# Sample heads stored from the dense results' tile, and a cast that waits for their computation

## Chip, cores and metric

One Trainium2 chip, one core of it. The metric is device time in microseconds (us): the median of three runs of the whole program, which is one inference step of a decoder layer. A profiled execution gives a trace with the time of every instruction and transfer.

## The reference

The layer normalises its inputs, multiplies them with one wide weight matrix, and sends column groups of the result through three mixers: mLSTM (a matrix memory, 4 heads x 256 columns), sparse attention and cross-attention. Their outputs, gated, are put side by side ("mix", 2048 columns), multiplied by `w_out`, normalised and added to the input. This is done for 512 prompt rows and, with state from caches, for 32 sample rows (8 sequences x 4 tokens). What bears on the change is the end of the mLSTM mixer and what follows it:

```
h = num / maximum(abs(den), exp(-m_t))[..., None]
...
mu = mean(h, axis=-1); var = mean(square(h - mu), axis=-1)
h = (h - mu) * rsqrt(var + LN_EPS) * head_norm
h = h * sigmoid(o_pre)
...
mix = concatenate([m_out * silu(m_gate), a_out * silu(a_gate), c_out * silu(c_gate)], axis=-1)
y = x + rms_norm(mix @ w_out, g_post)
```

For the sample rows each head also gives back an updated state matrix `C` (8 sequences x 4 heads of 256 x 256) and vector `n`.

## The kernel before

The program writes out its instructions engine by engine, each queue in program order; semaphores (`wait_ge`, `then_inc`) tie the queues together. TensorE multiplies and transposes, VectorE and ScalarE do elementwise work, GpSimd (POOL) computes low parts of weights, SyncE (SP) and ScalarE's queue issue the DMAs.

Dense products run as weight tiles of 512 columns, in 8 chunks of 256 weight rows. For precision each operand is split in a high part and a low part: ScalarE casts the high part, another engine subtracts it from the original to get the low part, and three products are summed. For weights `scalar_hi` (L398 to L404) waits for the buffer, issues the load of the chunk two further on (`scalar_load`, L393) and casts; `gpsimd_lo` (L408) subtracts. Four raw buffers `w_raw` take the loaded chunks in turn. The last four weight tiles (numbers `N_Y0` to `N_END`) are those of `w_out`; here this is called the output product. The matmuls of its 512 prompt rows are on L457 to L459, those of the sample rows on L445 and L446.

The stage ahead of the output product is the mLSTM of the sample rows. It loops over 32 pairs of head and sequence. For each pair VectorE updates a state matrix (L2315) and SP stores it to the output `s_C` (`sync_state_out`, L2101). After the eighth sequence of a head, `normalise_head` (L1936 to L1954) on VectorE divides and normalises the 32 x 256 outputs of that head and writes them, gated, to columns of `s_nat`, an area of 32 partitions inside the buffer that the profile calls `between`; its last instruction (L1954) counts up `hs_out`. Then VectorE updates `n` (L2325, counting up `sn_copied`) in `n_in8`, which lies in the fourth raw weight buffer, `w_raw[3]`.

After the last head SP runs `sync_states_end`: it waits for `sn_copied`, stores `n` (L2114), waits for `hs_out`, and stores the 32 x 1024 sample heads to the scratch tensor `mix_sample` in DRAM (L2116). Both transfers count up `sn_out`, which stands at 32 when both have landed. `sync_y_in` then waits for `sn_out` and loads all 2048 columns of `mix_sample` back as 32 rows (L222); after that it loads the residual rows (L2362). The other rows of the mix, four units of 128 prompt rows, are loaded a little earlier from the scratch tensor `mix_prompt` (L222, called from `sync_y_early`).

The five units of rows (four of the prompt, one of the sample) are turned and split for the output product in 20 groups of four 128-column blocks. TensorE transposes a group into one of six PSUM banks (`tensor_turn`, L297), ScalarE casts it to `x_hi` (`scalar_take_hi`, L315), VectorE subtracts to get `x_lo` (`vector_take_lo`, L327). With six banks TensorE can be six groups ahead of VectorE (L291). Before the first of these casts ScalarE waits for `sn_out` to reach 32, since `x_hi` occupies the area in which `s_nat` lies, and `s_nat` must not be overwritten before its store has read it. TensorE's first matmul of the output product waits until all 20 groups are subtracted.

`z_tile` holds dense results on their way out. In this stage its front is free; in the output product ScalarE writes squares to its first 512 columns and VectorE uses the second and third 512.

Of the kernel before, what the change touches and what calls it, by code (L numbers as in the profile page):

```python
# [4 lines left out]
def hybrid_decoder_step(nc, I, C, O):  # L5
# [9 lines left out]
    R = NB * NQ  # L15
    KT = D // P
    MT = S // P
    H = I["state_mlstm_C"].shape[2]
    MD = I["state_mlstm_C"].shape[3]
    MW = H * MD  # L20
# [50 lines left out]
    with ctx:  # L71
# [13 lines left out]
        mix_s = scratch("mix_sample", [R, D])  # L85
# [216 lines left out]
        def scalar_take_hi(act, u):  # L302
            n = unit_rows[u]
            if u == NU_NORM:
                act.wait_ge(chunk_used, CH * N_Y0)
                act.wait_ge(sn_out, 32)
            for j in range(NGRP):
                g = NGRP * u + j
                if u < NU_NORM:
                    src = turned[:, g % 2, 0:TG * n].rearrange("p (k r) -> p k r", k=TG)  # L310
                    act.wait_ge(row_scaled, g + 1)
                else:
                    src = turn_bank(u, g)[:, 0:TG * n].rearrange("p (k r) -> p k r", k=TG)
                    act.wait_ge(rows_turned, g + 1)
                nc.scalar.copy(unit_dest(u, j * TG, TG)[0], src).then_inc(hi_taken, 1)  # L315
                if j == NGRP - 1 and u < NU_NORM:
                    scalar_square(act, u)
                yield
# [76 lines left out]
        def scalar_hi(act, n, c, w=TN):  # L395
            j = CH * n + c
            if not (isinstance(n, int) and j < 2):
                act.wait_ge(chunk_used, j - 1)  # L398
            if isinstance(n, int) and n == N_Y0 and c == 1:
                for i in range(NCR):  # L400
                    act.wait_ge(cst_out[i], 16 * len(range(i, HB, NCR)))
            scalar_load(act, n, c + 2)
            act.wait_ge(w_loaded[c % RAWS], 16 * (CH // RAWS * n + c // RAWS + 1))
            nc.scalar.copy(w_hi[:, c % 2, :, 0:w], w_raw[:, c % RAWS, :, 0:w]).then_inc(chunk_hi, 1)  # L404
# [1063 lines left out]
        zt_free = z_tile[:, :, :].rearrange("p m n -> p (m n)")  # L1468

        def part(flat, off, shape):  # L1470
            n = 1
            for v in shape:
                n *= v
            names = "abc"[:len(shape)]
            return flat[:, off:off + n].rearrange(f"p ({' '.join(names)}) -> p {' '.join(names)}",
                                                  **dict(zip(names, shape)))
# [526 lines left out]
        rows_of = lambda v, n: v[0:n]  # L2003
# [9 lines left out]
        p_ws = rows_of(part(xh_free, XT + MD + 2 * H * R, [H, R]), R)  # L2013
        assert XT + MD + 3 * H * R + H * NB <= KT * (S + 2 * R)
        s_low = rows_of(part(zt_free, 0, [5 * MW // 2]), R)
        x_ext = part(zt_free, 0, [KT, NB, XW])
        cv_s = part(zt_free, 896, [KT, NB, NQ])
        cv_t = part(zt_free, 1408, [KT, NB, NQ])
# [91 lines left out]
                    sync_state_in(sp, p + NCR - 1)  # L2110

        def sync_states_end(sp):
            sp.wait_ge(sn_copied, H)
            sp.dma_start(O["s_n"][0], n_in8).then_inc(sn_out, 16)  # L2114
            sp.wait_ge(hs_out, H)
            sp.dma_start(mix_s[:, 0:MW], s_nat[:, 3 * MW:4 * MW]).then_inc(sn_out, 16)  # L2116

        def vector_mlstm_s_prep(dve):
            half = 5 * MW // 2
# [180 lines left out]
        def vector_mlstm_s(dve):  # L2300
            def mask_keys(p):
                h, b = p // NB, p % NB
                if p >= 2:
                    dve.wait_ge(u_done, p - 1)
                nc.vector.tensor_scalar(k_mask[:, p % 2, :], k_stack[:, h * MD:(h + 1) * MD].bitcast(F32), batch_4[:, b:b + 1], None,
                                        ALU.mult).then_inc(k_masked, 1)

            mask_keys(0)
            for p in range(HB):
                h, b = p // NB, p % NB  # L2310
                if p + 1 < HB:
                    mask_keys(p + 1)
                dve.wait_ge(u_done, p + 1)
                dve.wait_ge(ctt, p + 1)
                nc.vector.scalar_tensor_tensor(out=c_in[p % NCR], in0=c_in[p % NCR],  # L2315
                                               scalar=decay[:, p:p + 1],
                                               in1=S_UPD[:, :].rearrange("p (e d) -> p e d", e=2),
                                               op0=ALU.mult, op1=ALU.add).then_inc(upd_done, 1)
                if b == NB - 1:
                    dve.wait_ge(inter_done, p + 1)  # L2320
                    cols = slice(h * MD, (h + 1) * MD)
                    normalise_head(dve, S_OUT, R, c_e[0:R, MT, h:h + 1], s_nat[:, 3 * MW:4 * MW][:, cols],
                                   s_nat[:, 4 * MW:5 * MW][:, cols], hs_done, h)
                    dve.wait_ge(sn_done, h + 1)
                    nc.vector.scalar_tensor_tensor(out=n_in8[:, h, :], in0=n_in8[:, h, :], scalar=aT8[:, h:h + 1],  # L2325
                                                   in1=S_UPD[0:NB, 0:MD], op0=ALU.mult, op1=ALU.add).then_inc(sn_copied, 1)
                yield
# [426 lines left out]
```

## Time and profile before

| | |
|---|---|
| median of 3 runs | 1693.8 us (1693.52 to 1695.03) |
| profiled execution, its own time | 1701.46 us |
| span of its trace | 1699.8 us |
| TensorE matmuls busy | 1546.3 us, 91% of the span |
| VectorE, ScalarE, GpSimd busy | 44%, 32%, 40% of the span |

The profiled execution is one run, 7.7 us longer than the median; durations below come from it. A busy share is an average over stages: what a change is worth is read in the stage that it touches, from the chain of waits and from the engines' instructions in order of time.

### The profile page before, as it was taken

What the parts mean: (1) busy time and instruction counts of PE and PEld (TensorE: products, weight loads), DVE (VectorE), ACT (ScalarE), POOL (GpSimd) and SP (SyncE); (2) the same over time, 40 slices, a digit from 0 to 9 for tenths busy, and PEclk for the clock granted to TensorE, in tenths of its full rate; (3) what the DMA queues carried; (4) which work ended last, traced back from release to release, by engine and by line L of the source; (5) the groups of instructions that cost most, each with busy time, mean ns of one, the idle gap of its engine ahead of it and who ended that gap; (6) DMA issues with size and microseconds to landing.
All of it is one profiled execution on the core that took longest, in us unless ns stands there. A gap on an engine that the chain in (4) does not pass through costs nothing.

```text
span 1699.8 us, 20964 instructions
## 1 busy us (share of the span) xinstructions
PE 1546.3 (91%) x7694; PEld 1160.7 (68%) x7694; DVE 740.7 (44%) x1502; ACT 541.9 (32%) x859; POOL 680.0 (40%) x446
## 2 busy tenths in 40 slices
PE   6899999999999999999899999999746887699994
PEld 4677776577789878677667776777524545577773
DVE  6600010069810165686457637833117777410224
ACT  5622222312222243323143243243413543321221
POOL 2655542123433566676555455613201111133341
PEclk8999999999999999999999999999956888899997
DMA  6545541223323677776545474423761564722222
GB/s 212 174 117 146 148 140 50 65 64 113 115 86 100 202 215 235 218 221 189 188 127 172 120 225 142 146 93 106 262 168 46 180 198 156 281 87 83 78 86 105
DMA packets 137822, 249.08 MB, mean 147 GB/s; under 512 B 26526, under 2 KB 59410, under 8 KB 134446
## 3 DMA queue, kind: packets, MB, share of 16 engines
q10 hardware_dynamic: 66928, 122.86, 23.2%
q1 hardware_dynamic: 54162, 73.09, 13.4%
q0 software_dynamic: 16640, 51.92, 10.6%
q8 instruction: 57, 0.93, 0.2%
q14 instruction: 35, 0.28, 0.0%
HBM read 204.15 MB, written 43.66 MB: 146 GB/s over the span
## 4 chain that ended last, share of the span: by engine, by line
PE 76%; DVE 10%; DMA 5%; ACT 4%; issue 2%; POOL 1%; ACTq 1%; SPq 1%; DVEq 0%; POOLq 0%
PE acc L457 15%; PE acc L459 15%; PE acc L458 15%; PE acc L445 4%; PE acc L446 4%; PE acc L453 3%; PE acc L455 3%; PE acc L454 3%; PE ps_a L1312 1%; POOL w_lo L408 1%; ACT z_tile L500 1%; PE ps_c L1156 1%; PE ps_c L1393 1%; PE ps_a L1840 1%; PE acc L2251 1%
## 5 line engine op out<-in xcount | busy, mean ns | idle before, releaser
L408 POOL TENSOR_TENSOR w_lo<-w_raw,w_hi 128x1024 fp32r<-128x1024 f32 (+1 forms) x200 | 468.9, 2344 | 749.0 <-ACT w_hi L404 748.7
L457 PE MATMUL acc<-w_hi,x_hi 128*128 128x512 f32 (+1 forms) x1216 | 473.7, 390 | 3.7 <-POOL w_lo L408 1.9
L459 PE MATMUL acc<-w_hi,x_lo 128*128 128x512 f32 (+1 forms) x1216 | 464.5, 382 | 0.0
L458 PE MATMUL acc<-w_lo,x_hi 128*128 128x512 f32 (+1 forms) x1216 | 463.9, 381 | 0.0
L404 ACT CAST w_hi<-w_raw 128x1024 fp32r<-128x1024 f32 (+1 forms) x200 | 204.3, 1021 | 722.4 <-PE acc L446 679.6
L457 PEld LDWEIGHTS acc<-w_hi,x_hi 128*128 128x128 f32 x1216 | 229.5, 189 | 68.8 <-issue 19.3
L459 PEld LDWEIGHTS acc<-w_hi,x_lo 128*128 128x128 f32 x1216 | 229.1, 188 | 45.0
L458 PEld LDWEIGHTS acc<-w_lo,x_hi 128*128 128x128 f32 x1216 | 229.3, 189 | 41.9 <-issue 0.7
L445 PE MATMUL acc<-w_hi,x_hi 128*64 128x512 f32 (+1 forms) x368 | 142.1, 387 | 0.0
L446 PE MATMUL acc<-w_lo,x_hi 128*64 128x512 f32 (+1 forms) x368 | 141.4, 385 | 0.0
L453 PE MATMUL acc<-x_hi,w_hi 128*128 128x512 f32 x256 | 105.6, 413 | 0.0
L455 PE MATMUL acc<-x_lo,w_hi 128*128 128x512 f32 x256 | 100.4, 392 | 0.0
L454 PE MATMUL acc<-x_hi,w_lo 128*128 128x512 f32 x256 | 100.2, 392 | 0.0
L2393 DVE TENSOR_TENSOR arena<-arena (+1 forms) x16 | 14.0, 888 | 175.3 <-ACT arena L490 175.3
L1031 POOL DMA_INDIRECT arena<-in_cache_attn_k,keep x64 | 68.2, 1065 | 19.6 <-issue 19.6
L1031 POOL DMA_INDIRECT arena<-in_cache_attn_v,keep x64 | 65.9, 1030 | 14.5 <-issue 10.8
L446 PEld LDWEIGHTS acc<-w_lo,x_hi 128*64 128x64 f32 x368 | 49.7, 135 | 31.8 <-issue 0.8
L721 DVE COPY head_rows<-ps_c 128x512 f32<-128x512 f32 x1 | 0.7, 691 | 153.0 <-PE ps_b L711 153.0
L445 PEld LDWEIGHTS acc<-w_hi,x_hi 128*64 128x64 f32 x368 | 49.7, 135 | 23.8 <-issue 0.4
L500 ACT ACTIVATE z_tile<-acc,small 128x512 f32<-128x512 f32 (+3 forms) x79 | 52.5, 665 | 36.5 <-PE acc L459 21.0
L453 PEld LDWEIGHTS acc<-x_hi,w_hi 128*128 128x128 f32 x256 | 48.3, 189 | 21.3 <-issue 12.4
L1056 DVE TENSOR_TENSOR arena<-arena 128x1024 f32<-128x1024 f32 x32 | 44.4, 1389 | 36.8 <-DMA arena<-in_cache_attn_k,keep 33.6
(498 smaller groups left out, 1971.1 us busy)
## 6 DMA issues: line engine op xcount, KB each, us to landing
w_raw<-in_w_in ACTq DMA_DIRECT2D x136, 512.0 KB, 3.8
w_raw<-in_w_out ACTq DMA_DIRECT2D x32, 512.0 KB, 3.6
z_prompt<-z_tile ACTq DMA_DIRECT2D x52, 256.0 KB, 2.7
arena<-z_prompt SPq DMA_DIRECT2D x4, 2088.0 KB, 11.1
w_raw<-in_w_mem_kv ACTq DMA_DIRECT2D x16, 512.0 KB, 4.2
arena<-q_sample POOLq DMA_DIRECT2D x32, 256.0 KB, 4.1
w_raw<-in_w_in ACTq DMA_DIRECT2D x16, 300.0 KB, 3.0
x_in<-in_x_prompt SPq DMA_DIRECT2D x4, 1024.0 KB, 5.2
```

Of the source, the lines that this page charges most:

```text
L404: nc.scalar.copy(w_hi[:, c % 2, :, 0:w], w_raw[:, c % RAWS, :, 0:w]).then_inc(chunk_hi, 1)
L408: nc.gpsimd.tensor_tensor(out=w_lo[:, c % 2, :, 0:w], in0=w_raw[:, c % RAWS, :, 0:w], in1=w_hi[:, c % 2, :, 0:w].bitcast(F32), op=ALU.subt ...
L445: nc.tensor.matmul(acc[m][0:2 * R, 0:w], xs, wh, start=first, stop=False)
L446: last = nc.tensor.matmul(acc[m][0:2 * R, 0:w], xs, wl, start=False, stop=end)
L453: nc.tensor.matmul(acc[m][:, :], wh, xh, start=first, stop=False)
L454: nc.tensor.matmul(acc[m][:, :], wl, xh, start=False, stop=False)
L455: last = nc.tensor.matmul(acc[m][:, :], wh, xl, start=False, stop=end)
L457: nc.tensor.matmul(acc[m][:, 0:w], xh, wh, start=first, stop=False)
L458: nc.tensor.matmul(acc[m][:, 0:w], xh, wl, start=False, stop=False)
L459: last = nc.tensor.matmul(acc[m][:, 0:w], xl, wh, start=False, stop=end)
L500: nc.scalar.activation(z_tile[0:rows, m, 0:w], acc[m][0:rows, 0:w], ACT.Copy, scale=rstd(NU_MEM + m, rows)).then_inc(acc_read, 1)
L1031: pool.indirect_dma_start(out=got_v[s][:, c, :], out_offset=None, in_=v_rows if values else k_rows, in_offset=bass.IndirectOffsetOnAxis(ap ...
```

## The change

`normalise_head` now gets `o_m` as the place of its outputs, 32 partitions x 1024 columns at the front of `z_tile`, and no longer columns of `s_nat`. SP stores the sample heads from there, ahead of `n`. ScalarE's first cast of mixed rows waits for `hs_out` and `sn_copied`, counted up by VectorE's instructions, where it waited for `sn_out`. The wait for `sn_out` stands now in `scalar_hi`, at the second weight chunk of the first output tile, just ahead of the load that fills `w_raw[3]`.

```diff
@@ scalar_take_hi
             if u == NU_NORM:
                 act.wait_ge(chunk_used, CH * N_Y0)
-                act.wait_ge(sn_out, 32)
+                act.wait_ge(hs_out, H)
+                act.wait_ge(sn_copied, H)
@@ scalar_hi
             if isinstance(n, int) and n == N_Y0 and c == 1:
+                act.wait_ge(sn_out, 32)
                 for i in range(NCR):
                     act.wait_ge(cst_out[i], 16 * len(range(i, HB, NCR)))
             scalar_load(act, n, c + 2)
@@ buffers
         s_low = rows_of(part(zt_free, 0, [5 * MW // 2]), R)
+        o_m = rows_of(part(zt_free, 0, [MW]), R)
@@ sync_states_end
+            sp.wait_ge(hs_out, H)
+            sp.dma_start(mix_s[:, 0:MW], o_m).then_inc(sn_out, 16)
             sp.wait_ge(sn_copied, H)
             sp.dma_start(O["s_n"][0], n_in8).then_inc(sn_out, 16)
-            sp.wait_ge(hs_out, H)
-            sp.dma_start(mix_s[:, 0:MW], s_nat[:, 3 * MW:4 * MW]).then_inc(sn_out, 16)
@@ vector_mlstm_s
-                    normalise_head(dve, S_OUT, R, c_e[0:R, MT, h:h + 1], s_nat[:, 3 * MW:4 * MW][:, cols],
+                    normalise_head(dve, S_OUT, R, c_e[0:R, MT, h:h + 1], o_m[:, cols],
                                    s_nat[:, 4 * MW:5 * MW][:, cols], hs_done, h)
```

SP's queue at the end of the sample stage, before: four state stores, `n`, the sample heads, the load of the mixed sample rows and the first load of residual rows (`z_tile`, `w_raw`, `between`, `arena` and `mem_kv` are buffers on the chip, the other names tensors in DRAM).

```order
L2101 DMA out_s_C<-between 128x2x256 [waits upd_done] x4
L2114 DMA out_s_n<-w_raw 8x1024 [waits sn_copied]
L2116 DMA mix_sample<-between 32x1024 [waits hs_out]
L222 DMA arena<-mix_sample 32x2048 [waits conv_out,sn_out]
L2362 DMA arena<-in_x_prompt 128x2048 [waits cst_out4,cst_out5,cst_out3,cst_out6,cst_out2,cst_out7,cst_out1,cst_out0]
```

The same place after the change:

```order
L2104 DMA out_s_C<-between 128x2x256 [waits upd_done] x4
L2117 DMA mix_sample<-z_tile 32x1024 [waits hs_out]
L2119 DMA out_s_n<-w_raw 8x1024 [waits sn_copied]
L222 DMA arena<-mix_sample 32x2048 [waits conv_out,sn_out]
L2365 DMA arena<-in_x_prompt 128x2048 [waits cst_out4,cst_out5,cst_out3,cst_out6,cst_out2,cst_out7,cst_out1,cst_out0]
```

The two stores have changed places, the sample heads leave from `z_tile`, and the load behind them waits for both as before.

ScalarE's queue at the first cast of mixed rows, before (`acc` and `ps_c` are PSUM banks; L1959 is the last head's square root):

```order
L2294 COPY z_tile<-acc 128x2x256 [waits inter_done,ctt]
L2295 COPY z_tile<-z_tile 128x2
L1959 ACTIVATE keep_m<-keep_m 32x1 [waits var_m]
L315 CAST x_hi<-acc 128x4x128 [waits rows_turned,sn_out,chunk_used]
L315 CAST x_hi<-ps_c 128x4x128 [waits rows_turned]
```

and after:

```order
L2297 COPY z_tile<-acc 128x2x256 [waits inter_done,ctt]
L2298 COPY z_tile<-z_tile 128x2
L1961 ACTIVATE keep_m<-keep_m 32x1 [waits var_m]
L316 CAST x_hi<-acc 128x4x128 [waits sn_copied,rows_turned,hs_out,chunk_used]
L316 CAST x_hi<-ps_c 128x4x128 [waits rows_turned]
```

The cast has the same neighbours; of what it waits for, the transfer's `sn_out` has given way to the two counts of VectorE.

ScalarE's queue where the sample rows' casts end and the output product's second weight chunk begins, before:

```order
L315 CAST x_hi<-acc 128x4x32 [waits rows_turned] x3
L315 CAST x_hi<-ps_c 128x4x32 [waits rows_turned]
L393 DMA w_raw<-in_w_out 128x2x512 [waits cst_out4,cst_out3,cst_out5,cst_out2,cst_out6,cst_out1,cst_out7,cst_out0,chunk_used]
L404 CAST w_hi<-w_raw 128x1024 [waits w_loaded1]
```

and after:

```order
L316 CAST x_hi<-acc 128x4x32 [waits rows_turned] x3
L316 CAST x_hi<-ps_c 128x4x32 [waits rows_turned]
L394 DMA w_raw<-in_w_out 128x2x512 [waits cst_out3,cst_out4,cst_out2,cst_out5,cst_out1,cst_out6,cst_out0,cst_out7,sn_out,chunk_used]
L406 CAST w_hi<-w_raw 128x1024 [waits w_loaded1]
```

Here the issue of the weight load has got `sn_out` beside the state stores' counts (`cst_out`), which it had.

## Rows read from the trace of the kernel before

**Rows 1.** The page: busy time of each engine, share of the span, instructions.

```profile
PE 1546.3 (91%) x7694; PEld 1160.7 (68%) x7694; DVE 740.7 (44%) x1502; ACT 541.9 (32%) x859; POOL 680.0 (40%) x446
```

**Rows 2.** Chain of waits in order of time, 1453 to 1474 us: start us, us, what.

```profile
1453.86 1.98 SPq L2101
1455.88 0.86 SPq L2114
1456.79 5.68 DMA mix_sample<-between
...
1472.11 1.60 issue
1473.71 0.47 PE acc L457
```

**Rows 3.** VectorE, 1453 to 1474 us: start us, us, instruction, [idle before, releaser].

```profile
1453.89 0.46 DVE L2325 SCALAR_TENSOR_TENSOR w_raw<-w_raw,keep_m,acc 8x256 f32<-8x256 f32 x1
1463.16 0.69 DVE L327 TENSOR_TENSOR x_lo<-acc,x_hi 128x512 fp32r<-128x512 f32 x1 [8.81 <-ACT x_hi L315]
...
1472.74 0.67 DVE L327 TENSOR_TENSOR x_hi<-acc,x_hi 128x128 fp32r<-128x128 f32 x3
1473.33 0.28 DVE L327 TENSOR_TENSOR x_hi<-ps_c,x_hi 128x128 fp32r<-128x128 f32 x1
```

**Rows 4.** ScalarE in order of time, 1462 to 1488 us.

```profile
1462.54 0.58 ACT L315 CAST x_hi<-acc 128x512 fp32r<-128x512 f32 x1 [10.24 <-DMA mix_sample<-between]
...
1472.15 0.27 ACT L315 CAST x_hi<-ps_c 128x128 fp32r<-128x128 f32 x1
...
1480.83 1.05 ACT L404 CAST w_hi<-w_raw 128x1024 fp32r<-128x1024 f32 x1 [6.57 <-PE acc L446]
...
1487.19 1.05 ACT L404 CAST w_hi<-w_raw 128x1024 fp32r<-128x1024 f32 x1 [5.31 <-PE acc L446]
```

**Rows 5.** Landing of the load of the sample rows from scratch, issued at 1462.49.

```profile
DMA to landing us min/median/max: 3.1/3.1/3.1
```

**Rows 6.** TensorE in order of time, 1463 to 1473 us.

```profile
1463.90 1.11 PE L297 MATMUL acc<-ident,arena 128*128 128x128 f32 x4 [10.60 <-DVE x_lo L327]
...
1465.66 1.06 PE L297 MATMUL ps_a<-ident,arena 128*128 128x128 f32 x4
1466.52 1.06 PE L297 MATMUL ps_b<-ident,arena 128*128 128x128 f32 x4
...
1469.79 0.60 PE L297 MATMUL ps_a<-ident,arena 128*128 128x128 f32 x4
1470.23 0.60 PE L297 MATMUL ps_b<-ident,arena 128*128 128x128 f32 x4
1470.76 0.93 PE L297 MATMUL acc<-ident,arena 32*128 32x32 f32 x12
1471.68 0.43 PE L297 MATMUL ps_c<-ident,arena 32*128 32x32 f32 x4
```

**Rows 7.** TensorE after two shorter idle stretches.

```profile
1217.90 0.66 PE L1558 MATMUL ps_a<-ident,between 128*128 128x128 f32 x4 [2.91 <-DMA between<-in_cache_mem_k]
...
1314.60 3.08 PE L1863 MATMUL acc<-arena 128*1 128x256 f32 x8 [3.81 <-DVE between L1915]
```

**Rows 8.** Stretches: us, busy (count): PE PEld DVE ACT POOL, PEclk, DMA share, GB/s.

```profile
1311.00:1314.00 3.00, 0.00 (x0) 0.00 (x0) 2.79 (x12) 0.00 (x0) 0.00 (x0) 1.00 0.00 0
1314.00:1317.00 3.00, 2.40 (x7) 0.76 (x8) 2.63 (x12) 0.36 (x2) 0.00 (x0) 0.69 0.00 0
...
1459.00:1460.00 1.00, 0.00 (x0) 0.00 (x0) 0.00 (x0) 0.00 (x0) 0.00 (x0) 0.50 1.12 400
...
1468.00:1469.00 1.00, 1.00 (x8) 1.00 (x7) 1.00 (x3) 0.73 (x2) 0.00 (x0) 0.63 0.98 401
```

**Rows 9.** Landings of the four loads of mixed prompt rows, issued 1440.17 to 1441.5.

```profile
DMA to landing us min/median/max: 5.9/9.0/12.0
```

**Rows 10.** DMA issues, 1440 to 1480 us: count, KB each, median us to landing.

```profile
w_raw<-in_w_out ACTq DMA_DIRECT2D x1, 512.0 KB, 8.6
```

## The prediction

> **What bounds the kernel now.** I read the page first. TensorE is busy for 91% of the span [rows 1], so a stage away from its long matmul stretches can pay only where TensorE stands still. The chain of waits in order of time shows such a place between the sample stage and the output product [rows 2]: SP issues its last state store (1453.86, 1.98 us), the store of `n` (1455.88, 0.86 us) and that of the sample heads (1456.79), and the chain then lies for 5.68 us on that last transfer, to about 1462.5. From there it runs through casts, subtractions and transposes to the first matmul of the output product at 1473.71.
>
> The engines in order of time say who stands still. VectorE finishes the last head's `n` at 1453.89 + 0.46 = 1454.35 and is then idle for 8.81 us [rows 3]. ScalarE's first cast of mixed rows starts at 1462.54, after 10.24 us idle, released by the store of the sample heads [rows 4]. TensorE had filled its six banks and waits 10.60 us for VectorE [rows 6]. So all three engines wait for one transfer, although the work that they have next, the 16 groups of prompt rows, needs none of its data.
>
> Once released, VectorE sets the pace: its 16 prompt subtractions run without a gap from 1463.16 to 1472.74, 0.60 us each, the four of the sample rows then end at 1473.33 + 0.28 = 1473.61, and TensorE starts 0.10 us later [rows 2, 3].
>
> **The change, part by part.**
>
> *ScalarE's first cast* waits for VectorE's counts, complete at 1454.35. With a handoff of some 0.05 us it starts near 1454.4, and not at 1462.54: 8.1 us earlier. It has everything else: the last of the four prompt loads, issued by 1441.5, took the longest landing of 12.0 us, so it is there by 1453.5 [rows 9]. VectorE follows a cast's start by 0.62 us (1462.54 to 1463.16) and needs 9.58 us for 16 groups, so the prompt rows are done near 1464.6. These instructions now run while the queue still moves state stores. I charge nothing for it, since in the slice at 1468, with the DMA engines 0.98 busy, VectorE was busy throughout and kept that pace [rows 3, 8].
>
> *The sample rows* do not gain these 8.1 us. SP loads them only when both stores have landed. The two stores change places: the heads leave at 1455.88 and `n` behind them, 0.9 us later for it. The bytes ahead of them, the wait on both and SP's earlier release are the same, because SP is held by its own state store until 1455.84, long after `hs_out`. I therefore leave the landing at 1462.5; were the heads' earlier issue all that counted it would be 1455.88 + 5.68 = 1461.6, and if the issue of `n`, 0.86 us, came on top at the worst, 1463.4. Then come the load, 3.1 us [rows 5], to 1465.6; 0.1 us to start TensorE; 16 transposes of the sample rows, from 1470.76 to 1472.11 in the row, 1.35 us [rows 6]; the last cast, 0.27 us, and the last subtraction, 0.28 us [rows 3, 4], with two handoffs of 0.04 us; and 0.10 us to the first matmul. The sum is 1467.8, against 1473.71 before: **5.9 us gained**. Of the 8.1 us, 2.2 turn into a new wait: VectorE is done with the prompt rows at 1464.6, the sample rows are late next.
>
> *The clock* takes some of it back. TensorE's last prompt group needs the tenth subtraction, near 1461.0, and is turned by 1461.5; the sample rows come at 1465.7. That is an idle stretch of some 4.2 us where before there was one of 10.6 us followed by 8 us of transposes. Two other stretches bound it [rows 7, 8]: after 2.91 us idle the next four transposes take 0.66 us, near the 0.60 of the full clock and not the 1.06 of the lower one [rows 6]; after 3.81 us idle the granted clock, still 1.00 in the stretch at 1311, drops to 0.69 in the next one, so it fell to its lower level, 1.2 instead of 2.4 GHz. The latter is nearest, so I count on a fall. At the lower level a group of transposes takes 0.86 us (1465.66 to 1466.52) instead of 0.44 (1469.79 to 1470.23), so about double [rows 6]. After work resumed at 1463.90 the clock came back within the slice at 1468 (0.63 granted there), some 4.8 us later [rows 8]. Resumed at 1465.7, it would be back near 1470.5, leaving 2.7 us of the output product at the lower level, a loss of 1.35 us. With the sample transposes doubled as well (another 1.35 us, and 1.4 us at the lower level left over, worth 0.7) it is 2.05 us. If it does not fall the loss is 0. I take **1.0 us**, half of the larger; nothing makes this term a gain, as the output product began at the full clock before.
>
> *The wait for `sn_out` in `scalar_hi`* costs nothing. Behind it stand the load into `w_raw[3]` and the second chunk's cast, and for that cast GpSimd and TensorE wait. But the sample rows' load starts only at `sn_out` = 32, and ScalarE has cast these rows just before, so the count is there. If it were not, the price would begin only where the second chunk is late: TensorE needs it one chunk after its start, 6.36 us by the casts at 1480.83 and 1487.19, which each wait for a chunk to be used up [rows 4].
>
> *Writing the heads to `z_tile`* keeps VectorE's instructions in number and shape. I count nothing.
>
> **Sum.** 5.9 - 1.0 = 4.9 us. The profiled execution took 1701.46 us, so such an execution would take 1696.6. Its span holds all of the terms; what lies outside stays. It stands 7.7 us above the median of the runs shown, and I carry the difference over to the median: 1693.8 - 4.9 = **1688.9 us**, 0.29% less. About 0.2%, 3.4 us, is what a measurement of this kernel can tell from no change.
>
> A row against a rule: the trace charges 5.68 us for the store of the sample heads after its issue, and some 8.1 us of wait in all [rows 2, 3]. The Trainium skill, "DMA: Bandwidth & Descriptors", section "Anatomy of one DMA — SWDGE (gpsimd) path", has about 2.0 us plus the bytes at 436 GB/s for one DMA. For 128 KB that makes an estimated 2.3 us, and the sum by it would be a gain of 2.3 us, 1691.5. The trace does not agree for this place: here the store stands behind state stores in its queue.
>
> **The rivals.**
>
> *All of the 8.1 us.* If the stores landed 2 us or more earlier than the load now needs, the sample rows would be ready with the prompt rows and nothing would be late: 1693.8 - 8.1 = 1685.7. For it speaks that the heads are now issued first. Against it: both stores must land, and the queue ahead is unchanged. 0.05.
>
> *A cold start.* The light sample transposes do not bring the clock back, it counts from the first full matmul: 4.8 us at the lower level lose 2.4, the transposes 1.35, together 3.75. The gain is 2.15, the time 1691.6, no change by the bound. For it: 32 columns per transpose is little work, the 3.81 us row. Against it: before, the clock came back during transposes, and part of the 4.8 us is then already over. 0.12. The Trainium skill, "TensorE: Matmul & The Clock Gate", section "HAM oscillation — how this bites in real kernels", tells this as a rule: a wait for a DMA between batches of matmuls can put the array back to half rate, so the next batch starts cold. By that rule it would be this rival; the 3.81 us stretch agrees that the clock falls.
>
> *No queue in unprofiled runs.* Profiling makes an execution 7.7 us longer; were it the transfers, the store would land bare. The nearest bare transfer is the load, 3.1 us. Issued at VectorE's 1454.0 it would land at 1457.1, the wait removed would be 2.7 us, and the time 1691.1, no change by the bound. Against it: in the stretch at 1459 the DMA engines are 1.12 busy at 400 GB/s [rows 8], which is traffic and not an effect of the profile. 0.05.
>
> *Nothing is released.* The casts start early but the first matmul waits for something else at the old time: 1693.8. Landed prompt loads and a loaded first weight chunk speak against it. 0.03.
>
> *Slower, by the weight loads.* The residual rows' loads start at 1463 as before, but the output product starts 5.9 us earlier into them, and its fourth weight chunk, issued behind the last sample cast near 1467.7, must share the queue. It is needed two chunks after the start, at 1467.8 + 2 x 6.36 = 1480.5: 12.8 us after its issue. It took 8.6 us [rows 10]. Beyond 12.8 us it costs one to one; 12.0 us, the longest landing in rows 9, still costs nothing. For slower by over 0.2% it must take 12.8 + 4.9 + 3.4 = 21.1 us, which gives 1697.2. 0.04, with whatever else the shift may collide with.
>
> **How the numbers follow.** The forecast, with its clock term anywhere from 0 to 2.05 us (1687.9 to 1690.0), has 0.71. Faster is the forecast and the first rival, 0.76; same is the cold start, the missing queue and no release, 0.20; slower is the last, 0.04. The range takes in the clock term's bounds, the landing's (0.9 us to either side), the cold start at its upper end, and stays above the first rival: 1686.6 to 1691.8.
>
> **What would show it.** ScalarE's first cast near 1454.4 on this scale, released by VectorE; VectorE's 16 prompt subtractions gapless, then idle for about 1 to 2 us; that wait ended by TensorE's sample transposes, and theirs by the load from `mix_sample`, issued near 1462.5; the first matmul of the output product some 13.4 us after the last update of `n`, where it was 19.4; a granted clock of 0.50 for some of the first 3 us of it. No wait ahead of the load into `w_raw[3]`. It would be wrong if the store landed at another time, if VectorE's pace slowed beside the stores, or if the weight chunks stalled.

## The result, and the profile after

Over 22 runs each, the changed kernel takes 1692.26 us (median; 1686.34 to 1695.65) and the kernel before 1694.95 us (1692.58 to 1698.42). The ratio is 0.9983, with a 95% interval of 0.9975 to 0.9991: 2.9 us faster, between 1.5 and 4.2. That is faster, by less than the 4.9 us (0.29%) that were forecast, and 1692.26 lies above the range's upper end of 1691.8. Of the 3.4 us between 1688.9 and 1692.26, 1.15 are the median of before itself, which was 1693.8 in three runs and is 1694.95 in 22; the rest, 2.2, is gain that did not come. The 0.46 us beyond the range are less than that shift of the start, so the upper end was missed partly by chance; the missing 2 us of gain are not chance, as 4.9 lies above the interval. Two executions of the runs below, 2237 us of the kernel before and 2779 us of direct, were in a slow state and are left out of the ratios.

The profiled execution of the changed kernel took 1693.29 us. The page, as in [rows 1]:

```profile
span 1691.6 us, 20966 instructions
...
PE 1543.9 (91%) x7694; PEld 1159.0 (69%) x7694; DVE 738.0 (44%) x1502; ACT 542.0 (32%) x859; POOL 680.3 (40%) x446
```

Its span is 8.2 us shorter than before's, which is not the gain: the part ahead of the last update of `n` is 4.5 us shorter here, by chance (see before_again). The stage has to be read from that update on. The chain of waits in order of time, answering to [rows 2]:

```profile
1451.17 0.80 SPq L2117
1452.01 5.79 DMA out_s_n<-w_raw
1457.81 3.08 DMA arena<-mix_sample
1460.93 1.32 PE acc L297 x12
1462.25 0.43 PE ps_c L297 x4
1462.68 0.73 issue
1463.41 0.77 PE acc L459
```

The prompt rows have left the chain. It runs now over the landing of the stores, the load of the sample rows, their transposes, and the first matmul (L459 is the old L457). ScalarE and VectorE in order of time, answering to [rows 3, 4]:

```profile
1450.02 0.58 ACT L316 CAST x_hi<-acc 128x512 fp32r<-128x512 f32 x1 [2.22 <-DVE w_raw L2328]
...
1472.67 1.05 ACT L406 CAST w_hi<-w_raw 128x1024 fp32r<-128x1024 f32 x1 [7.83 <-PE acc L448]
```

```profile
1449.40 0.46 DVE L2328 SCALAR_TENSOR_TENSOR w_raw<-w_raw,keep_m,acc 8x256 f32<-8x256 f32 x1
1450.64 0.69 DVE L328 TENSOR_TENSOR x_lo<-acc,x_hi 128x512 fp32r<-128x512 f32 x1 [0.78 <-ACT x_hi L316]
...
1459.62 0.68 DVE L328 TENSOR_TENSOR x_lo<-ps_b,x_hi 128x512 fp32r<-128x512 f32 x1
1461.73 1.15 DVE L328 TENSOR_TENSOR x_hi<-acc,x_hi 128x128 fp32r<-128x128 f32 x3 [1.44 <-ACT x_hi L316]
1463.01 0.29 DVE L328 TENSOR_TENSOR x_hi<-ps_c,x_hi 128x128 fp32r<-128x128 f32 x1
```

The first cast follows the update of `n` (end 1449.86) by 0.16 us and not by 8.19; VectorE does the 16 prompt groups in 9.66 us, and then idles 1.44 us for the sample rows. The first matmul comes at 1463.41 - 1449.86 = 13.55 us after the update, 19.36 us before. TensorE, answering to [rows 6], and the stretches, as in [rows 8]:

```profile
1451.39 1.11 PE L297 MATMUL acc<-ident,arena 128*128 128x128 f32 x4 [2.57 <-DVE x_lo L328]
...
1460.93 1.32 PE L297 MATMUL acc<-ident,arena 32*128 32x32 f32 x12 [3.51 <-DMA arena<-mix_sample]
...
1463.41 0.77 PE L459 MATMUL acc<-w_hi,x_hi 128*128 128x512 f32 x1 [0.73 <-issue]
1463.97 0.63 PE L460 MATMUL acc<-w_lo,x_hi 128*128 128x512 f32 x1
```

```profile
1460.00:1461.00 1.00, 0.07 (x1) 0.07 (x2) 0.29 (x1) 0.00 (x0) 0.00 (x0) 1.00 0.76 254
1461.00:1462.00 1.00, 1.00 (x12) 1.00 (x12) 0.27 (x1) 0.40 (x2) 0.00 (x0) 0.60 0.99 410
...
1467.00:1468.00 1.00, 1.00 (x4) 0.81 (x3) 0.00 (x0) 0.00 (x0) 0.28 (x1) 0.50 1.03 311
1468.00:1469.00 1.00, 1.00 (x6) 0.83 (x5) 0.00 (x0) 0.00 (x0) 0.00 (x0) 0.99 0.92 305
```

Here is the rest. The granted clock is still 1.00 in the slice in which the sample transposes begin, falls while they run (0.60 at 1461), and stays at 0.50, 1.2 GHz, until 1468. Most of the sample transposes and 4.6 us of the output product run at the lower clock; a matmul lasts 0.63 us in the rows, and 0.39 when the clock is back. Before, the same 16 transposes and 1.60 us idle stood ahead of the product [rows 2, 6], and the clock stayed up:

```profile
1472.00:1473.00 1.00, 0.11 (x2) 0.00 (x0) 1.00 (x4) 0.41 (x3) 0.00 (x0) 1.00 0.13 49
1473.00:1474.00 1.00, 0.29 (x1) 0.30 (x2) 0.67 (x5) 0.79 (x1) 0.00 (x0) 1.00 0.80 156
```

ScalarE's cast of the third weight chunk, which waits until the first is used up, tells the price of the lower clock: it comes 1472.67 - 1463.41 = 9.26 us after the first matmul, where it came 1480.83 - 1473.71 = 7.12 us after it [rows 2, 4]. So 5.81 us are gained up to the first matmul and 2.14 given back. From the update to the end of the span the kernel takes 1691.6 - 1449.86 = 241.7 us, against 1699.8 - 1454.35 = 245.4 [rows 3]: 3.7 us.

### The profile page after: what moved, and what is told of

Its sections match the earlier page's. It is cut to its first block, busy times and chain, and to the rows that moved or that the text cites. A ratio compares the mean times of both kernels' runs of the same rounds, so it can differ in the third digit from the quotient of the medians.

```text
span 1691.6 us, 20966 instructions
## 1 busy us (share of the span) xinstructions
PE 1543.9 (91%) x7694; PEld 1159.0 (69%) x7694; DVE 738.0 (44%) x1502; ACT 542.0 (32%) x859; POOL 680.3 (40%) x446
## 3 DMA queue, kind: packets, MB, share of 16 engines
q1 hardware_dynamic: 54162, 73.09, 13.4%
## 4 chain that ended last, share of the span: by engine, by line
PE 77%; DVE 9%; DMA 5%; ACT 4%; issue 2%; POOL 1%; ACTq 1%; SPq 1%; DVEq 0%; POOLq 0%
PE acc L459 15%; PE acc L461 15%; PE acc L460 15%; PE acc L447 4%; PE acc L448 4%; PE acc L455 3%; PE acc L457 3%; PE acc L456 3%; POOL w_lo L410 1%; PE ps_a L1314 1%; PE ps_a L1842 1%; ACT z_tile L502 1%; PE ps_c L1395 1%; PE ps_c L1158 1%; PE ps_a L1383 1%
## 5 line engine op out<-in xcount | busy, mean ns | idle before, releaser
L459 PE MATMUL acc<-w_hi,x_hi 128*128 128x512 f32 (+1 forms) x1216 | 473.8, 390 | 2.8 <-POOL w_lo L410 1.9
L459 PEld LDWEIGHTS acc<-w_hi,x_hi 128*128 128x128 f32 x1216 | 229.5, 189 | 68.0 <-issue 18.4
L457 PE MATMUL acc<-x_lo,w_hi 128*128 128x512 f32 x256 | 100.2, 391 | 0.0
L1058 DVE TENSOR_TENSOR arena<-arena 128x1024 f32<-128x1024 f32 x32 | 41.0, 1282 | 35.1 <-DMA arena<-in_cache_attn_k,keep 28.8
```

The source lines that it names most:

```text
L457: last = nc.tensor.matmul(acc[m][:, :], wh, xl, start=False, stop=end)
L459: nc.tensor.matmul(acc[m][:, 0:w], xh, wh, start=first, stop=False)
```

## The experiments

Two theories at first. **A**: the missing gain is the lower clock at the start of the output product. **B**: the earlier start is lost in the output product for another reason, such as its loads. Further rivals stand in the expectations. In the table, "first cast", "first matmul" (of the output product) and "end of span" are times from the end of the last update of `n`, worked out as above from one trace of each kernel; "third cast" is the time from the first matmul to the cast of the third weight chunk. All times are us; the ratio is to the kernel before, run beside it, with its interval. before_again and order_back were executed once and have no ratio.

| kernel | first cast | first matmul | third cast | end of span | ratio |
|---|---|---|---|---|---|
| before | 8.19 | 19.36 | 7.12 | 245.4 | 1 |
| before_again | 8.40 | 19.77 | 7.07 | 245.8 | |
| move_only | 8.54 | 19.72 | 7.11 | 245.8 | 0.9993 (0.9982 to 1.0004) |
| changed | 0.16 | 13.55 | 9.26 | 241.7 | 0.9983 (0.9975 to 0.9991) |
| again | 0.17 | 14.45 | 8.66 | 242.1 | 0.9978 (0.9963 to 0.9993) |
| order_back | 0.17 | 14.43 | 8.86 | 242.2 | |
| warm14 | 0.17 | 13.73 | 8.71 | 241.3 | 0.9970 (0.9954 to 0.9986) |
| warm_both | 0.17 | 14.66 | 7.08 | 240.7 | 0.9977 (0.9965 to 0.9989) |
| direct | 0.17 | 11.33 | 8.62 | 238.9 | 0.9972 (0.9958 to 0.9987) |
| direct_warm | 0.16 | 12.74 | 7.67 | 239.4 | 0.9965 (0.9952 to 0.9978) |
| direct_even | 0.17 | 11.80 | 7.09 | 237.8 | 0.9959 (0.9940 to 0.9979) |
| late_post | 0.17 | 11.34 | 8.69 | 239.0 | 0.9963 (0.9946 to 0.9979) |

The intervals of the ratios are 1.4 to 3.3 us to either side and overlap among the kernels with the new wait, so the times alone order none of these. The stage of their traces does: the end comes 219.0 us, within 0.1, after the sum of first matmul and third cast in all twelve.

**again**: the changed kernel unaltered.

> The changed kernel once more, as the yardstick for the others on this chip. Theory A: the stage gains 5.8 us up to the first matmul of the output product, and gives about 2.2 us back because the first weight chunk starts at the lower clock (8.6 us from the first matmul to the second chunk instead of 6.5). So 2 to 4 us under the kernel before, ratio about 0.998; in the trace the first matmul of the output product 13.4 us (13.2 to 13.7) after the end of the last update of n, and the first chunk 8 us or more. Rival B: the missing gain has nothing to do with the clock and the first profile caught a chance; then this trace shows a first chunk of 6.5 us and the time is still only 2 to 4 us under the kernel before.

Slow start again, 8.66 us to the third cast. The first matmul came 0.9 us later than in the first trace; 0.64 of it is the sample rows' load, issued 8.59 us after the update and not 7.95. End of span 242.1: 3.4 us better than before, and the ratio, 0.9978, agrees. Rival B's condition, a first chunk at full pace, was not met.

**move_only**: the wait put back, the rest as changed.

```diff
             if u == NU_NORM:
                 act.wait_ge(chunk_used, CH * N_Y0)
-                act.wait_ge(hs_out, H)
-                act.wait_ge(sn_copied, H)
+                act.wait_ge(sn_out, 32)
```

> The change with one part undone: ScalarE's first cast of mixed rows waits for the landed stores again; the place of the heads in the dense results' tile and the order of the stores stay as changed. Theory A: all of the gain is in that wait, so this equals the kernel before, ratio 0.9995 to 1.0005, with the first matmul 19.0 to 19.4 us after the last update of n. Rival C: the heads' earlier store or their new place is worth something by itself; then up to 0.9 us less, 0.9995.

ScalarE's first cast is back behind the landing:

```profile
1462.66 0.59 ACT L315 CAST x_hi<-acc 128x512 fp32r<-128x512 f32 x1 [10.60 <-DMA out_s_n<-w_raw]
```

The stage is that of the kernel before, 245.8 us to the end, and the ratio holds 1. The first matmul came at 19.72, above the 19.0 to 19.4 that were expected; before_again's 19.77 shows that this is spread. So the heads' place and the order of the stores are worth nothing that shows by themselves, and the gain is in the wait.

**order_back**: the stores in their old order.

```diff
         def sync_states_end(sp):
-            sp.wait_ge(hs_out, H)
-            sp.dma_start(mix_s[:, 0:MW], o_m).then_inc(sn_out, 16)
             sp.wait_ge(sn_copied, H)
             sp.dma_start(O["s_n"][0], n_in8).then_inc(sn_out, 16)
+            sp.wait_ge(hs_out, H)
+            sp.dma_start(mix_s[:, 0:MW], o_m).then_inc(sn_out, 16)
```

> The changed kernel with the two stores in their old order, n ahead of the sample heads. Theory A: the load of the sample rows waits for both, and the queue ahead of them sets when they land; so it is issued 7.9 to 8.6 us after the last update of n, as in the changed kernel's two traces (7.95 and 8.59 us) and the one before (8.14 us). Rival C: the order is worth something: then 0.9 us later, 8.9 us or more.

The load of the sample rows was issued at 1456.09, 8.23 us after the update, inside the expected 7.9 to 8.6 and between the changed kernel's two traces, 7.95 and 8.59. The 0.9 us of rival C did not appear.

**before_again**: the kernel before, unaltered.

> The kernel before once more, to see how far one execution differs from another. The stage: first cast 8.2 us after the last update of n, first matmul 19.4 us, third chunk's cast 7.1 us after it, end of the span 245.4 us, each within 0.5 us. The part ahead of the last update of n, 1454 us in the first trace and in move_only's and 1449.5 to 1450.5 us in the four others: if this is chance, it lies anywhere between; if the changed wait reaches back, it is 1454 again.

The stage repeats within 0.5 us. The part ahead of the last update of `n` took 1447.9 us, where it took 1454.35 in the first trace; over the twelve traces it lies between 1446.0 (direct_warm) and 1454.4 (direct_even). So it is chance, and a single trace's span says nothing about a change of 3 us; the stage, which repeats, does.

**warm14**: TensorE kept at work ahead of the wait for the sample rows, by matmuls whose results are not used.

```diff
         def tensor_turn(pe, u):
             n = unit_rows[u]
+            if u == NU_ALL - 1:
+                pe.wait_ge(chunk_lo, CH * N_Y0 + 1)
+                pe.wait_ge(ct_copied, HB)
+                for i in range(14):
+                    nc.tensor.matmul(acc[3][:, :], w_hi[:, 0, i % KC, 0:P], w_hi[:, 0, i % KC, :], start=True, stop=True)
             pe.wait_ge(*rows_signal(u))
```

> The changed kernel with 14 matmuls of 128 x 512 added on TensorE between the last prompt transposes and the wait for the sample rows, into a bank that is free there; their results are not used. At the full clock they take 14 x 0.23 = 3.2 us of an idle stretch of 3.5 to 4 us. Theory A: TensorE does not fall to the lower clock, the sample transposes take 1.35 us instead of 1.75 and the first chunk 6.5 us instead of 8.6, so 2.2 to 2.6 us under the changed kernel, some 5.5 us under the kernel before, ratio about 0.9967. Rival B: the clock is not what is missing; the time stays at the changed kernel's, ratio about 0.998.

TensorE in order of time:

```profile
1456.79 3.46 PE L285 MATMUL acc<-w_hi 128*128 128x512 f32 x14
1461.28 0.93 PE L302 MATMUL acc<-ident,arena 32*128 32x32 f32 x12 [1.03 <-DMA arena<-mix_sample]
...
1463.19 0.47 PE L464 MATMUL acc<-w_hi,x_hi 128*128 128x512 f32 x1 [0.73 <-issue]
...
1463.72 0.52 PE L466 MATMUL acc<-w_hi,x_lo 128*128 128x512 f32 x1
1464.04 0.63 PE L464 MATMUL acc<-w_hi,x_hi 128*128 128x512 f32 x1
```

The long idle stretch is filled and the sample transposes run at the full clock (0.93 us for 12, before 0.93 as well [rows 6]). Yet the output product has the full clock for less than three matmuls and then the lower one: 0.63 us each from 1464.04 on. The expected 6.5 us of the first chunk did not come, nor the 2.2 us. The ratio, 0.9970, lies near the 0.9967 that was expected, but by luck: its interval takes in the other theory's 0.998 as well, and the stage ended only 0.4 to 0.8 us earlier than in the changed kernel. Theory A in its first form, that the long idle stretch alone brings the clock down, fell. What remained ahead of the fall were 1.03 us idle, the light transposes and 0.73 us idle.

**warm_both**: the same, with one such matmul behind each of the first three groups of sample transposes and three behind the last.

```diff
                 last.then_inc(rows_turned, 1)
+                if u == NU_ALL - 1:
+                    if j == 0:
+                        pe.wait_ge(chunk_lo, CH * N_Y0 + 1)
+                        pe.wait_ge(ct_copied, HB)
+                    for i in range((1, 1, 1, 3)[j]):
+                        nc.tensor.matmul(acc[3][:, :], w_hi[:, 0, i % KC, 0:P], w_hi[:, 0, i % KC, :], start=True, stop=True)
             yield
```

> The changed kernel with matmuls added on TensorE, their results not used, in both idle stretches: 14 ahead of the wait for the sample rows as in warm14, and one behind each of the first three groups of sample transposes and three behind the last. In warm14 the clock held through the sample transposes and fell 0.6 us into the output product, after 1.03 us idle, 1.2 us of light transposes and 0.73 us idle. Theory A: with this second stretch filled it does not fall, ScalarE's cast of the third weight chunk comes 7.1 us after the first matmul, as before the change, and not 8.6 to 9.3 us, and the end of the span 239.8 to 240.4 us after the last update of n (241.4 in warm14, 241.8 and 242.1 in the changed kernel, 245.4 before). Against the kernel before: 5 to 5.5 us, ratio about 0.9968. Rival D: the lower clock at the start of the output product comes from the product's own start, whatever went ahead; then it starts slow again and this is no better than warm14.

The stretches show no fall once the sample rows have come:

```profile
1462.00:1463.00 1.00, 1.00 (x9) 0.67 (x7) 0.29 (x1) 0.31 (x2) 0.00 (x0) 1.00 1.02 393
...
1464.00:1465.00 1.00, 1.00 (x7) 0.81 (x7) 0.46 (x2) 0.28 (x2) 0.00 (x0) 1.00 1.00 401
...
1467.00:1468.00 1.00, 1.00 (x6) 0.84 (x5) 0.00 (x0) 0.00 (x0) 1.00 (x1) 1.00 0.84 221
```

The third cast comes 7.08 us after the first matmul, as before the change. That speaks for A against D: the product is the same, and with other work ahead of it it starts at pace, as it does in the three traces with the old wait. The end of the span, 240.7 us, is 0.3 us above what was expected, since the matmuls among the transposes take time: from the first sample transpose (1461.70) to the first matmul (14.66 us after the update) it is 3.54 us, and 2.48 in the changed kernel. The clock is thus worth 1.6 to 2.2 us here (8.66 to 9.26, less 7.08), and the filling costs part of that again. The measured ratio, 0.9977, shows no gain over the changed kernel; the stage alone does.

**direct**: no round trip. The sample heads' 8 blocks of 128 columns are transposed from `o_m` itself; the other columns of `mix_sample` are loaded with the prompt rows.

```diff
@@ tensor_turn
             pe.wait_ge(*rows_signal(u))
+            if u == NU_ALL - 1:
+                pe.wait_ge(hs_out, H)
...
-                    last = nc.tensor.transpose(bank[:, i * n:(i + 1) * n], rows_buffer(u)[0:n, k * P:(k + 1) * P],
+                    rows = o_m if u == NU_ALL - 1 and k * P < MW else rows_buffer(u)[0:n, :]
+                    last = nc.tensor.transpose(bank[:, i * n:(i + 1) * n], rows[:, k * P:(k + 1) * P],
@@ sync_states_end
-            sp.wait_ge(hs_out, H)
-            sp.dma_start(mix_s[:, 0:MW], o_m).then_inc(sn_out, 16)
@@ sync_y_early
             sync_rows(sp, NU_NORM, NU_NORM + MT)
+            sp.wait_ge(conv_out, 16 * (2 * (CK - 1) + 2))
+            sp.dma_start(mix_rows[MT][:, MW:D], mix_s[:, MW:D]).then_inc(mix_in[MT][0], 16)
@@ sync_y_in
-            sp.wait_ge(sn_out, 32)
-            sp.wait_ge(conv_out, 16 * (2 * (CK - 1) + 2))
-            sync_rows(sp, NU_NORM + MT, NU_ALL)
```

("..." marks lines left out. The wait in `scalar_hi` is for 16, as one transfer is left.)

> The sample heads are transposed straight from the tile to which VectorE writes them; they are not stored to the scratch tensor and not loaded back, and the other columns of the sample rows are loaded early, with the prompt rows. Theory A: what is late next in the changed kernel is this round trip. Without it TensorE turns the sample rows right behind the prompt rows, VectorE's 20 subtractions run without a gap, the first matmul of the output product comes 11.3 us after the last update of n (13.4 in the changed kernel, 19.4 before), and since TensorE is never idle for more than about 3 us after the casts begin, the first chunk takes 6.5 us. So 7 to 8 us under the kernel before, ratio about 0.9955. If the clock falls all the same: 5.5 to 6 us under, 0.9966. Rival B: the gain of an earlier start is lost in the output product, whatever its reason; then this is no more than 1 us better than the changed kernel, 0.9975.

```profile
1457.91 0.94 PE L300 MATMUL acc<-ident,z_tile 32*128 32x32 f32 x8
1459.02 0.43 PE L300 MATMUL acc<-ident,arena 32*128 32x32 f32 x4 [0.17 <-DVE x_lo L331]
1459.62 0.43 PE L300 MATMUL ps_c<-ident,arena 32*128 32x32 f32 x4 [0.17 <-DVE x_lo L331]
1461.64 0.77 PE L462 MATMUL acc<-w_hi,x_hi 128*128 128x512 f32 x1 [1.60 <-issue]
```

```profile
1461.00:1462.00 1.00, 0.36 (x1) 0.39 (x2) 0.60 (x4) 0.81 (x1) 0.00 (x0) 0.76 0.94 385
1462.00:1463.00 1.00, 1.00 (x3) 0.78 (x3) 0.00 (x0) 0.23 (x1) 0.69 (x1) 0.50 1.05 442
```

The first matmul comes at 11.33 us, as expected: what was late next in the changed kernel is the round trip, 2.2 to 3.1 us of it. But the product starts at the lower clock once more (0.77 us for its first matmul, third cast 8.62), although TensorE is now idle for 1.60 us at most between the last prompt transposes and the product. So the end is 238.9 us, 6.5 to 6.9 better than before's 245.4 and 245.8 and not the full 8; the branch "if the clock falls all the same" forecast 5.5 to 6.

**direct_warm** and **direct_even**: direct, with added matmuls among the sample transposes as in warm_both, (1, 1, 1, 6) behind the four groups in the one, (2, 2, 2, 3) in the other, whose diff this is.

```diff
                 last.then_inc(rows_turned, 1)
+                if u == NU_ALL - 1:
+                    if j == 0:
+                        pe.wait_ge(chunk_lo, CH * N_Y0 + 1)
+                        pe.wait_ge(ct_copied, HB)
+                    for i in range((2, 2, 2, 3)[j]):
+                        nc.tensor.matmul(acc[3][:, :], w_hi[:, 0, i % KC, 0:P], w_hi[:, 0, i % KC, :], start=True, stop=True)
```

> The kernel without the sample heads' round trip (direct), with matmuls added whose results are not used: one behind each of the first three groups of sample transposes and six behind the last, which fill the 1.6 us idle ahead of the output product. Theory A: first matmul 11.3 us after the last update of n as in direct, the third chunk's cast 7.1 us after it and not 8.6, the span's end 237.3 to 237.8 us after the update of n (238.9 in direct). Against the kernel before: 7.5 to 8 us, ratio about 0.9953. Rival D: it starts at the lower clock all the same, 238.9 us, 0.9962.

> The kernel without the sample heads' round trip, with the added matmuls (results not used) spread more evenly: two behind each of the first three groups of sample transposes, three behind the last. In direct_warm one behind each group did not hold the clock: it fell 10.64 us after the last update of n, the six behind the last group then ran at the lower clock and pushed the first matmul from 11.3 to 12.7 us. Theory A: with more matmul work among the transposes the clock holds, the first matmul comes 11.3 to 11.6 us after the update of n, the third weight chunk's cast 7.1 us after it, the span's end 237.3 to 237.8 us after the update of n (245.4 to 245.8 before). Against the kernel before 7.5 to 8 us, ratio about 0.9955. If the clock falls again: 238.9 to 239.4 us, 0.9963.

In direct_warm the clock fell 0.3 us into the last six, which took 2.65 us (an estimated 1.5 at the full clock, from the 14 in 3.46 us of warm14) and pushed the first matmul to 12.74. Its stage ends 0.5 us later than direct's, and neither of the two forecasts, 11.3 us or the third cast at 7.1, came. With two behind each group, in one trace, the clock held. TensorE in direct_even:

```profile
1465.01 0.43 PE L300 MATMUL ps_c<-ident,arena 32*128 32x32 f32 x4
1465.37 0.96 PE L308 MATMUL acc<-w_hi 128*128 128x512 f32 x3
1466.17 0.47 PE L468 MATMUL acc<-w_hi,x_hi 128*128 128x512 f32 x1
1466.47 0.39 PE L469 MATMUL acc<-w_lo,x_hi 128*128 128x512 f32 x1
```

First matmul at 11.80, 0.2 us later than expected, third cast at 7.09, end 237.8 us: 7.6 to 8.0 us better than the two traces of before, and 3.9 to 4.3 than the two of the changed kernel. It is the shortest stage of all. Its ratio, 0.9959 (0.9940 to 0.9979), beats the kernel before; against the changed kernel's 0.9983 (0.9975 to 0.9991) the intervals still touch.

**late_post**: the changed kernel, with one 1 MB load taken out from ahead of the stores.

```diff
             sync_rows(sp, NU_NORM, NU_NORM + MT)
-            sp.dma_start(g_post, I["norm_post"][0:1, :].broadcast_to([P, D])).then_inc(gp_in, 16)
@@ sync_y_in, behind the residual rows' loads
+            sp.dma_start(g_post, I["norm_post"][0:1, :].broadcast_to([P, D])).then_inc(gp_in, 16)
```

> The changed kernel with one 1 MB load, that of the output norm's weights for 128 rows, moved from ahead of the last head's state stores to behind the residual rows' loads. Theory E: what stands ahead of the sample heads' store in SP's queue sets when it lands. 1 MB at the 390 GB/s of that stretch is 2.7 us, so the load of the sample rows is issued some 5.3 to 6 us after the last update of n and not 7.8 to 8.6, and the first matmul of the output product 2 to 2.5 us earlier, 11.3 to 12 us after it. Against the changed kernel 2 us less, more if the shorter idle stretch leaves the clock up. Rival F: the landing takes its 6 us after the issue whatever stands ahead; then nothing moves, 13.5 to 14.5 us.

SP in order of time:

```profile
1447.64 0.72 SPq L2117 DMA_DIRECT2D mix_sample<-z_tile  x1
...
1453.68 0.31 SPq L222 DMA_DIRECT2D arena<-mix_sample  x1
```

The load of the sample rows is issued 1453.68 - 1448.00 = 5.68 us after the update, 2.3 to 2.9 us earlier than in the changed kernel, and the first matmul comes at 11.34. So what stands ahead in the queue moves the load, and rival F's outcome, that nothing moves, is out. But the start is at the lower clock here too (8.69), so the end is 239.0 us. From the store's issue to the load's it is still 6.04 us (6.64 and 6.62 in the changed kernel's two traces): most of what was saved lies ahead of the issue, in SP being free earlier, and F's premise, that the landing takes its 6 us after the issue, comes out nearly right.

## Why the prediction missed

*The release.* Right. ScalarE's first cast follows VectorE by 0.16 us where 0.05 was put, VectorE's pace beside the state stores is unchanged, the prompt rows end at 10.44 us after the update (10.3 forecast).

*The new wait.* Right in kind and short in size by 0.1 to 1.1 us: the chain runs over the sample rows' landing, load and transposes, the first matmul was put at 13.4 us after the update and came at 13.55, 14.45 (again) and 14.43 (order_back). The landing, left at its place with 0.9 us to either side, moved by 0.6 us between traces; the sample transposes took 1.75 us (1460.93 to 1462.68), 1.91 in the two others, and not 1.35.

*The wait in `scalar_hi`*, the heads' new place and the order of the stores: nothing, as put (move_only, order_back; no wait on the load stands in the chain).

*The clock.* This step failed. That the clock would fall was right; the term was too small. It was put at 1.0 us, between bounds of 0 and 2.05, and measured 2.14 us in the output product and 0.40 in the sample transposes, 2.5 in all (again 1.54 and 0.56, order_back 1.74 and 0.56). The prediction counted the clock's return from the start of these transposes, 4.8 us, so that at most 2.7 us of the product were left at the lower clock. In the first trace it came back 7.1 us after that start, at 1468, and 4.6 us of the product ran at the lower clock. The ground for the fall, the length of the idle stretch, does not hold either. In direct the clock fell with no idle stretch over 1.60 us between the last prompt transposes and the product. And in all nine traces with the new wait TensorE is idle for the same 2.57 us ahead of the seventh group of prompt transposes. In five of them the clock fell there, as in the changed kernel's first trace (1.11 us for that group); in four it did not, as in again:

```profile
1452.05 0.66 PE L297 MATMUL acc<-ident,arena 128*128 128x128 f32 x4 [2.57 <-DVE x_lo L328]
```

That early fall cost nothing, as VectorE kept its pace. What in the stage decides on the fall, and when the clock returns, the runs do not show. With 13.55 to 14.45 us for the first matmul and 1.54 to 2.14 us for the clock, the sum of the prediction's terms is 3.2 to 3.7 us in the traces of the changed kernel, again and order_back (19.36 less the first matmul, less the loss in the product), within the measured interval of 1.5 to 4.2.

*The rivals.* The cold start, given 0.12, came near: a clock that returns only some 4.8 us into the product (4.6 in the first trace), 1691.6 us. Its price was too high, 3.75 us in place of about 2.5: it had the transposes double, and they grew by 0.4 to 0.6 us. The missing queue, by which the gain would have been 2.7 us, fits the median by luck: late_post shows the queue at work, and the traces show the wait as 8 us. Its premise, that profiling makes an execution 7.7 us longer, does not hold, as the later profiled executions lie between 1.2 us below (direct_warm) and 6.9 above (move_only) their kernel's median. The Trainium skill's "DMA: Bandwidth & Descriptors" (section "Anatomy of one DMA — SWDGE (gpsimd) path") has its fit for DMAs that GpSimd issues. This store is SP's, and the 2.3 us estimated by that fit come near the measured 2.9 by the same luck. All of the 8.1 us was nearly in reach, but for another kernel: direct_even has 7.6 to 8.0. The slower rival did not come, but its load did slow down: the fourth weight chunk landed 12.2 us after its issue (8.6 before), against the 12.8 that were free; the casts behind the third come at the same 6.36 us as before.

What stays open is the exact share of the clock in the unprofiled runs, since one execution of each kernel was traced. In all six traces of the new wait without matmuls among the sample transposes (changed, again, order_back, warm14, direct, late_post) the output product runs some of its first 5 us at the lower clock, and in none of the three with the old wait.

## What to carry to other kernels

When a wait is moved off the path, follow the clock as well as the chain: a stage of light transposes and short waits just ahead of a long product can make the product start at the lower clock, and here that took a third of what the earlier start had gained. Count a transfer's landing from what stands ahead of it in its queue, and see first whether the data need the trip at all: without the round trip the stage ended at 238.9 us and not at 241.7 or 242.1, nearly as much again as the change itself gained. Read a change of a few us in its own stage, from a fixed instruction to the end, when the rest of the program wanders by 8 us from one execution to the next.

## What the runs showed of the hardware

The granted clock could fall with only short idle stretches and light work just ahead: in direct with 2.14 us of 32-column transposes and 1.60 us idle, in late_post with 1.58 us idle, such transposes and 1.00 us idle. It did not have to: before, it stayed at 1.00 through 1.35 us of the same transposes and 1.60 us idle, and one and the same idle stretch of 2.57 us brought it to 0.50 in five traces and not in four. So the length of an idle stretch alone does not tell, and one trace is thin ground for what holds the clock. The Trainium skill, "TensorE: Matmul & The Clock Gate", section "HAM oscillation — how this bites in real kernels", tells of waits for a DMA that put the array back to half rate. The traces agree on the half rate (a granted clock of 0.50 and not 1.00), and show it here without a long wait as well.

In direct_even, with two matmuls of 128 x 512 behind each group of four transposes, it did not fall; in direct_warm, with one, it did; in warm_both it stayed up with one, behind 14 more just ahead, and what made that difference was not tried. Each of the three was traced once.
